# Four tiles per loop turn in place of two, in both prompt loops of a decoder step

## The edit

All ten loops (two on each of the five engines) run TILES // 4 = 2 turns of four tiles in place of TILES // 2 = 4 turns of two. The four tiles of a turn are written out one behind the other; p stays the tile's parity. The tiles' own instructions, buffers, waits and signals are the same. The two waits of ScalarE whose value is worked out from the loop counter itself are rewritten so that each tile waits for the same value as before.

```diff
-            with pe.Fori(0, TILES // 2) as it:
-                for p in range(2):
-                    t = it * 2 + p
+            with pe.Fori(0, TILES // 4) as it:
+                for q in range(4):
+                    t, p = it * 4 + q, q % 2
...
-                    squares_x("A", t, 0, 1 - p, it * 16 + 32)
+                    squares_x("A", t, 0, 1 - p, it * 32 + 32 + q // 2 * 16)
...
-                    squares_x("B", t, 0, p, (it + 6 + p) * 16)
+                    squares_x("B", t, 0, p, (it * 2 + q // 2 + 6 + p) * 16)
```

More of the change, by code:

```diff
@@ L518, in prepare @@
                         .then_inc(stage_in[s].sem, 16)
-            with sp.Fori(0, TILES // 2) as it:
-                for p in range(2):
-                    t = it * 2 + p
+            with sp.Fori(0, TILES // 4) as it:
+                for q in range(4):
+                    t, p = it * 4 + q, q % 2
                     sp.wait_ge(x_stored.sem, x_stored.after("A", t, -1))
@@ L1368, in _ @@
             k_unit_, v_unit = unit_b[:, SLOT_K:SLOT_K + 1], unit_b[:, SLOT_V:SLOT_V + 1]
-            with act.Fori(0, TILES // 2) as it:
-                for p in range(2):
-                    t = it * 2 + p
+            with act.Fori(0, TILES // 4) as it:
+                for q in range(4):
+                    t, p = it * 4 + q, q % 2
                     squares_heads("A", t, "qm", (ua(0),)).then_inc(scr_in.sem, 1)
@@ L1912, in _ @@
             own.loop(1 + 3 + 2 + 3)
-            with dve.Fori(0, TILES // 2) as it:
-                for p in range(2):
-                    t = it * 2 + p
+            with dve.Fori(0, TILES // 4) as it:
+                for q in range(4):
+                    t, p = it * 4 + q, q % 2
                     own.tile(t)
@@ L2346, in _ @@
             own.loop(9)
-            with pool.Fori(0, TILES // 2) as it:
-                for p in range(2):
-                    t = it * 2 + p
+            with pool.Fori(0, TILES // 4) as it:
+                for q in range(4):
+                    t, p = it * 4 + q, q % 2
                     own.tile(t)
```

## The program it belongs to

```python
# layer A (pooling), layer B (sliding window attention over one shared K/V)
z = rms_norm(x, norm) @ w_in             # [mixer | mixer gate | memory query | memory gate]
ya = pool_mixer(u_ext, pos, mix_w, scale) * silu(gp)      # layer A
ys = swa_banded(q, k, v, sinks) * silu(gq)                # layer B, window 128
ym = memory_branch(qm, gm, q_gain, mem_k, mem_v)          # 4 heads into 256 memory tokens
x  = x + concatenate([mixer, ym]) @ w_out
```

## Baseline

| | |
|---|---|
| median of 3 runs | 1665.72 us (1664.82 to 1669.06) |
| time of the profiled execution | 1671.8 us |
| its span, first to last instruction | 1670.0 us |
| TensorE busy | 1539.7 us, 92% |
| VectorE, ScalarE, GpSimd busy | 51%, 33%, 31% |
| mean granted TensorE clock | 0.967 of full speed |

### Its profile

How to read it: one execution, slowest core, us unless ns; L and a number is a source line. 1 busy time by engine, 2 the same in 40 slices (tenths; PEclk the granted TensorE clock), 3 DMA queues, 4 the chain that set the end, 5 groups by cost and what they waited for, 6 DMA issues and landing times.

```text
span 1670.0 us, 32455 instructions
## 1 busy us (share of the span) xinstructions
PE 1539.7 (92%) x12867; PEld 1185.7 (71%) x12867; DVE 843.6 (51%) x1777; ACT 544.3 (33%) x1352; POOL 514.7 (31%) x369
## 2 busy tenths in 40 slices
PE   5847999999999999988999999999999999999976
PEld 3626888888888888864776757767576675767744
DVE  3756554555455455524554626446364462735522
ACT  2253241423324133221523415244151431614330
POOL 0115443443533344231313213142132322214210
PEclk9878999999999999997999999999999999999986
DMA  9031231221222122297010010100101001010040
GB/s 394 27 142 78 89 127 52 102 85 69 102 101 102 65 89 89 101 368 279 1 52 1 1 52 1 51 1 1 52 1 51 1 2 52 1 51 1 16 172 26
DMA packets 25121, 127.38 MB, mean 76 GB/s; under 512 B 2455, under 2 KB 3095, under 8 KB 12518
## 3 DMA queue, kind: packets, MB, share of 16 engines
q1 hardware_dynamic: 24830, 124.88, 19.2%
q10 hardware_dynamic: 144, 0.37, 0.1%
HBM read 87.64 MB, written 39.74 MB: 76 GB/s over the span
## 4 chain that ended last, share of the span: by engine, by line
issue 52%; POOL 26%; PE 12%; DVE 5%; ACT 2%; DMA 1%; POOLq 1%; SPq 0%; ACTq 0%; DVEq 0%
PE ps_z L689 5%; POOL tiny_sb L2265 5%; POOL ph_sb L2401 3%; POOL pm_sb L2307 3%; POOL pm_sb L2289 2%; POOL big_sb L2270 2%; POOL w_x_sb L2296 2%; POOL ph_sb L2361 2%; POOL ph_sb L2359 1%; POOL big_sb L2272 1%; POOL ph_sb L2365 1%; PE ps_z L655 1%; PE ps_t L632 1%; DVE xn_sb L1610 1%; PE ps_z L703 1%
## 5 line engine op out<-in xcount | busy, mean ns | idle before, releaser
L666 PE MATMUL ps_z<-xn_sb,w_in_sb 128*128 128x256 f16 (+1 forms) x4752 | 505.7, 265 | 15.9 <-DVE pm_sb L1650 9.8
L666 PEld LDWEIGHTS ps_z<-xn_sb,w_in_sb 128*128 128x128 f16 x4752 | 425.7, 98 | 82.8 <-issue 21.3
L689 PE MATMUL ps_z<-pm_sb,w_out_sb 128*128 128x256 f16 x3072 | 345.9, 273 | 0.0
L689 PEld LDWEIGHTS ps_z<-pm_sb,w_out_sb 128*128 128x128 f16 x3072 | 299.0, 98 | 38.6 <-issue 4.5
L2265 POOL TENSOR_TENSOR tiny_sb<-tiny_sb 128x8 f32<-128x8 f32 (+5 forms) x74 | 108.5, 1466 | 601.4 <-DVE tiny_sb L1656 306.8
L655 PE MATMUL ps_z<-w_in_sb,xn_sb 128*128 128x512 f16 (+2 forms) x840 | 181.7, 376 | 0.0
L1200 ACT ACTIVATE scr_sb<-ps_z,tiny_sb 128x256 f32<-128x256 f32 (+2 forms) x94 | 42.5, 489 | 374.8 <-PE ps_z L655 295.5
L655 PEld LDWEIGHTS ps_z<-w_in_sb,xn_sb 128*128 128x128 f16 (+1 forms) x840 | 82.9, 99 | 94.1 <-issue 0.2
L1647 DVE TENSOR_REDUCE tiny_sb<-scr_sb 128x8 f32<-128x512 f32 (+3 forms) x64 | 38.0, 593 | 219.5 <-ACT scr_sb L1200 139.1
L1730 DVE SCALAR_TENSOR_TENSOR x_buf_sb<-ps_z,tiny_sb,x_buf_sb 128x512 f32<-128x512 f32 x64 | 48.1, 751 | 118.5 <-PE ps_z L689 118.5
L2401 POOL TENSOR_TENSOR ph_sb<-ph_sb,tiny_sb 128x512 f32<-128x512 f32 x48 | 53.1, 1106 | 161.2 <-DVE tiny_sb L2102 161.2
(11 more groups left out here) (287 smaller groups left out, 2126.7 us busy)
## 6 DMA issues: line engine op xcount, KB each, us to landing
x_buf_sb<-x SPq DMA_DIRECT2D x18, 1024.0 KB, 4.9
w_x_sb<-w_b SPq DMA_DIRECT2D x18, 1024.0 KB, 5.8
x<-x_buf_sb SPq DMA_DIRECT2D x9, 1024.0 KB, 4.1
y<-x_buf_sb SPq DMA_DIRECT2D x9, 1024.0 KB, 3.9
parts<-ph_sb SPq DMA_DIRECT2D x16, 512.0 KB, 3.0
parts<-w_x_sb SPq DMA_DIRECT2D x16, 512.0 KB, 3.3
w_in_sb<-parts SPq DMA_DIRECT2D x8, 1024.0 KB, 10.2
w_out_sb<-w_mem SPq DMA_DIRECT2D x4, 1024.0 KB, 18.6
```

Of the source, the lines that this page charges most:

```text
L666: last = mm(ps_z[:, b, half * NT:half * NT + n], w_split[:, g, ws, kc, half * P:(half + 1) * P], xs[:, x, kc, 0:n], start=(kc == 0 and ws ...
L689: done = mm(ps_z[:, b, half * NT:(half + 1) * NT], w_out_split[:, g, ws, kc, half * P:(half + 1) * P], gated_parts[:, x, kc, :], start=sta ...
```

## Measured

About level: a run takes 0.39% less time than it did.

The kernel with four tiles a turn takes 1663.16 us (median of 22 runs, 1655.36 to 1667.70); the kernel before takes 1669.12 us over 22 runs of its own. The ratio is 0.9961, with a 95% interval from 0.9950 to 0.9971: 6.5 us less, between 4.8 and 8.3. The upper end of the forecast range was 1663 us; it was made from a base of 1665.72 us, and by that base the ratio gives 1659.2 us, inside the range. The profiled execution took 1661.46 us, its span is 1659.7 us.

A forecast was written before the change was run, and what follows sets the result against it. TensorE, busy for 92% of the span, was taken as the bound; 3.7 us in loop A and 4.6 us in loop B, 8.3 us together, off 1665.7 us gave 1657.4 us, range 1654 to 1663 us.

The forecast's parts named there:

- The branch on TensorE is the cost: TensorE's tile borders: removing two taken branches in each loop saves 3.7 us in A and 4.6 us in B.
- The rival by parity: TensorE's borders: the pause belongs to the odd tile's end, not the branch; no change, 1665.7 us; chance 0.08.
- hardly anything else on TensorE: TensorE's waits in both loops: the border gaps, 5.4 us and 6.0 us, are nearly all of them.
- The rule of 108 ns against the row: TensorE's branches: at 108 ns each, four would be worth an estimated 0.4 us; the prediction took the profiled windows instead.
- Other engines: nothing: Branches on the engines other than TensorE cost nothing now, so taking them away gains nothing.
- The longer bodies: Instruction fetches of other engines in loop A: more packets, cost taken as nothing, at most one late fetch of 2.24 us.
- Slower by late blocks on ScalarE or VectorE: Loop A's chain to TensorE's column sums: code fetched late, 2.24 us for each of eight tiles, 1675 us; chance 0.04.
- The branches left: One branch behind tile 3 in each TensorE loop, taken at 2.12 and 1.83 us; price could move from nothing to double.
- half is given back: TensorE's two remaining branches get twice as dear, 4.0 us more, leaving a gain of 4.3 us, 1661.4 us; chance 0.06.
- First turn, sample stages and preparation don't change: Outside the repeated tiles of the two loops: no change in time was expected.

The follow-up runs named there:

- pe_four_only: Against the kernel before, only TensorE's two loops run four tiles a turn, the other engines keep two; ratio 0.9953.
- eight_tiles: Against the kernel before, all engines run all eight tiles in one turn, so no branch is taken back; ratio 0.9925.
- short_loop: Kernel before, with the column sums in each tile of loop A repeated once in place and three times in a short inner loop; ratio 1.0141.
- four_again: The four-tile kernel run and traced a second time, nothing changed; ratio to the kernel before 0.9950.
- pe_eight_only: Against the kernel before, only TensorE runs all eight tiles in one turn, the other engines keep two; ratio 0.9944.
- pause_5_shifted: Kernel before, TensorE's tiles 0 to 3 written out, then two turns of two; 64 more instructions ahead of loop B; A 425.78 us, B 610.80 us, one execution.

## Looking back

### Why the prediction was right, and where a term was off

*The branch on TensorE is the cost.* Right, and by the mechanism it named: the pauses behind tiles 1 and 5 are gone, all windows there are 70.63 and 101.4 us, pe_four_only gives the whole gain, and every far branch holds the sequencer for 3.3 to 3.9 us around one packet of code. The rival by parity fell with eight_tiles. One reading on the way was wrong: "hardly anything else on TensorE" holds for loop A; in loop B the wait for GpSimd (7.6 us) is larger than the pauses' 6.0 us. It comes in every tile and is 7.7 us after the change (850 to 1490 us), so the sum doesn't suffer.

*The rule of 108 ns against the row.* The row holds. The Trainium skill, "Advanced Engine Details and Errata", Control Flow Timing, has about 108 ns for a compare-and-branch; the trace of short_loop has 76 to 83 ns for one that isn't taken and 207 to 243 ns for a taken one to near code, so it agrees in the order of size only. The 3.3 to 3.9 us are for a taken one to code that is not there.

*Other engines: nothing.* Right within what the ratio can tell, 1.0007. The longer bodies do fetch more (34 to 46 packets), as expected; some 0.3 us at the last tile of a turn in B is what can be seen of them.

*Slower by late blocks on ScalarE or VectorE.* Did not come; TensorE's wait for GpSimd at its column sums is as before, 2.0 us in six tiles of A where the earlier trace rows have 1.9.

*The branches left.* This term was mis-sized. It was put at 2.12 + 1.83 = 4.0 us, what the middle ones cost before. It measured 1.80 + (2.63 + 1.71) = 6.1 us in the first trace and 2.35 + 1.67 + 2.44 + 1.68 = 8.1 us in four_again: the pauses themselves were in the range of before (1.64 to 2.18 us), but with four tiles run without one they mostly lose the clock too, a cost that the prediction put at nothing. That takes 8.3 us down to 6.1 and 3.8 us in the loops. It is the rival "half is given back", at half its strength in the first trace and in full in the second, by the clock and not by the fetch.

*The number.* Forecast 1657.4 us, measured 1663.16. The 5.8 us are 3.4 of the base (1665.72 us was the median of three runs, 1669.12 us that of 22) and 2.3 of the gain (8.3 against 6.0 by the medians, 6.5 by the ratio). That the 6.0 us of the medians and the 6.1 us of the first trace's loops agree is in part luck: the second trace has 3.8 us in the loops, while its ratio, 0.9950, means 8.3 us. The rest lies outside the stretches, where the prediction expected no change ("First turn, sample stages and preparation don't change"): there single traces differ by several microseconds, and no run here tells how much of that is the change's.

### What to carry to other kernels

Cut a trace into windows from the same product of one turn's tiles to the next, and compare windows that differ only in a branch: the excess is the price of the branch back, here 1.8 to 2.4 us on the bound engine and nothing that shows on the others. Look at the branch instruction itself as well: its length less the work queued ahead of it is the pause. To save it, take the branch less often on the bound engine alone, or put the border behind its longest instructions, which hid it here without more code. A rare pause is not as cheap as a frequent one: after a long run at full clock a pause of 2 us cost 1.7 us more, so what is left of a removed cost must be measured again.

### What the runs showed that was not expected

- One branch stopped TensorE twice, 1.7 to 2.2 and then, three products on, 3.3 to 4.1 us; a target shortly ahead of the end of a code block fits that. 64 instructions of shift removed the second stop and 6.2 us.
- Straight code seems to run dry too: in the sample stage of A, with products of 64 columns, TensorE stands with nothing to wait for, 1.6 us before and 0.5 us after (the L666 row of the waits above); before, a packet of q8 ended 1.45 us ahead of the product behind this stop. TensorE's instructions there are the same, only their place in the code moved. That this is the fetch was not tried.
- From the start of tile 7 in A to that of tile 0 in B the traces lie between 123.5 (pe_eight_only) and 129.0 us (before), leaving out pause_5_shifted with its extra products, and the window of tile 0 in A is 79.6 to 81.1 us in some and 84.0 to 84.3 us in others, leaving out short_loop (79.85 and 79.70 us in the two traces of the four-tile kernel, 84.28 in pe_four_only with the same program on TensorE). Of the 10.3 us between the spans of before and after, 4.2 us are outside the loops' stretches, the sum of such moves in both directions; their cause was not looked for.
